# Block two's feed-forward stages: one gate and up pair in two as seven block products over token halves

### Which function is being tuned?

```python
def swiglu(x, w_gate, w_up, w_down):
    return (jax.nn.silu(x @ w_gate) * (x @ w_up)) @ w_down

def second_block(x, ...):
    for l in range(DEPTH):                      # DEPTH = 2
        x = layer_norm(ALPHA * x + 0.5 * swiglu(x, ffn1_w_gate[l], ffn1_w_up[l], ffn1_w_down[l]), ...)
        ...
        x = layer_norm(ALPHA * x + 0.5 * swiglu(x, ffn2_w_gate[l], ffn2_w_up[l], ffn2_w_down[l]), ...)
    return x
```

### Which lines change?

A gate piece and an up piece are the two rows of a 2 x 2 matrix of weight blocks, whose columns are the lower and the upper half of the 1024 inputs. The tokens are a 2 x 2 matrix too: halves of the inputs by halves of the 512 tokens. The product of the two is 8 block products; the change makes it from 7, with sums of weight blocks and of token blocks as operands, and sums of the products behind it. A block product is 4 blocks of 128 x 128, three matmuls of 256 tokens each. This is done for gate 1 and up 1 (slots 2 and 3) of every round but a stage's first: `SEVEN_AT` gives 3, 4 and 3 rounds in the three parts. TensorE makes slots 0 and 1 as before.

- Four sums of token blocks are made once a stage by VectorE (`token_sums`), their high parts by ScalarE.
- Four sums of weight blocks are made for each seven-product by GpSimd (`weight_sums`), their high parts by ScalarE, their low parts by VectorE.
- The high parts of slots 2 and 3 are made by ScalarE, the low parts by VectorE, for the round that is about to use them; of slot 3 the upper half alone.
- The products lie in halves of `scp[0]`, `scp[1]`, `spare` and `outp`. VectorE adds them up into a gate and an up result in `evac` and `raw`; ScalarE's silu is behind the gate's sum.
- The loops over rounds on TensorE, ScalarE and VectorE are written out.

The diff, cut to its core:

```diff
+HALF_K = PIECE // 2
+SUMS = 4
+SUM_ORDER = (0, 2, 1, 3)
+SEVEN_AT = [[1 if part == 0 else 0, r_gu] for part, r_gu in enumerate(R_GU)]
...
+            def seven(rnd, gp, count):          [TensorE]
...
+                def one(n, half, high, low, x_high, x_low):
+                    to = seven_banks[n][:, halves[half]]
+                    for k in range(SLOTS):
+                        w = slice(k * P, (k + 1) * P)
+                        pe.matmul(to, high[:, w], x_high[:, k, :], start=k == 0, stop=False)
+                        pe.matmul(to, high[:, w], x_low[:, k, :], start=False, stop=False)
+                        mm = pe.matmul(to, low[:, w], x_high[:, k, :], start=False, stop=k == SLOTS - 1)
+                    return mm
...
+                pe.wait_ge(evacuated[1], gp)
+                pe.wait_ge(split_done, rnd * SLOTS + 3)
+                one(0, 0, wH[:, g, lower], wL[:, g, lower], quarter(opH, 0, 0), quarter(opL, 0, 0))
+                one(0, 1, wH[:, g, upper], wL[:, g, upper], quarter(opH, 1, 0), quarter(opL, 1, 0)
+                    ).then_inc(pieces_done, 1)
+                pe.wait_ge(split_done, rnd * SLOTS + SLOTS)
+                pe.wait_ge(t_low, (count // SEVENS + 1) * SUMS)
+                one(1, 0, wH[:, u, upper], wL[:, u, upper], *tokens(3)).then_inc(pieces_done, 1)
+                summed(1, 1, 0, *tokens(0))
+                summed(2, 0, 2, *tokens(2))
+                summed(2, 1, 1, *tokens(1)).then_inc(late_sevens, 1)
+                summed(3, 0, 3, quarter(opH, 1, 1), quarter(opL, 1, 1)).then_inc(late_sevens, 1)
...
-                    with pe.Fori(1 if part == 0 else 0, r_gu) as r:
-                        four(r + rounds, r * 2 + gps)
+                    for r in range(*SEVEN_AT[part]):
+                        for j in range(2):
+                            group(j, r + rounds, gps if r == 0 else r * 2 + gps - 1)
+                        seven(r + rounds, r * 2 + gps, count)
+                        count += 1
...
+                def seven_highs(rnd):               [ScalarE]
+                    for slot, cols in ((2, slice(0, PIECE)), (3, upper)):
+                        act.wait_ge(w_loaded[slot], rnd * 16 + 16)
+                        act.wait_ge(pieces_done, (rnd - 1) * SLOTS + (slot + 1))
+                        copy(wH[:, slot, cols], wraw[:, slot, cols]).then_inc(s_high, 1)
+                    for n, i in enumerate(SUM_ORDER):
+                        act.wait_ge(s_summed, seven * SUMS + (n + 1))
+                        copy(sumH[:, i, :], space[:, 28 + i, :]).then_inc(s_high, 1)
...
+                for i in range(SUMS):
+                    act.wait_ge(t_summed, seven // SEVENS * SUMS + (i + 1))
+                    copy(tokens_of(scaledH, i), tokens_of(squares, i)).then_inc(t_high, 1)
...
+                def token_sums():                   [VectorE]
+                    sums = [tokens_of(squares, i) for i in range(SUMS)]
+                    if biased_at is not None:
+                        dve.wait_ge(x_biased, biased_at)
+                    dve.tensor_tensor(sums[0], quarter(xT, 0, 1), quarter(xT, 0, 0), ALU.subtract).then_inc(t_summed, 1)
...
+                    for i in range(SUMS):
+                        dve.wait_ge(t_high, seven // SEVENS * SUMS + (i + 1))
+                        dve.tensor_tensor(tokens_of(scaledL, i), sums[i], tokens_of(scaledH, i).bitcast(F32),
+                                          ALU.subtract).then_inc(t_low, 1)
...
+                def weight_sums(rnd):               [VectorE]
+                    dve.wait_ge(s_summed, (seven + 1) * SUMS)
+                    for slot, cols in ((2, slice(0, PIECE)), (3, upper)):
+                        dve.wait_ge(s_high, highs + (slot - 1))
+                        dve.tensor_tensor(wL[:, slot, cols], wraw[:, slot, cols], wH[:, slot, cols].bitcast(F32),
+                                          ALU.subtract).then_inc(split_done, 1)
+                    dve.drain()
+                    for n, i in enumerate(SUM_ORDER):
+                        dve.wait_ge(s_high, highs + (n + 3))
+                        dve.tensor_tensor(sumL[:, i, :], sums[i], sumH[:, i, :].bitcast(F32), ALU.subtract
+                                          ).then_inc(s_low, 1)
...
+                def seven_hidden(r):                [VectorE]
+                    dve.wait_ge(first_copied, seven + 1)
+                    dve.tensor_tensor(gate_sum[:, halves[0]], p2_, first_seven, ALU.add)
+                    dve.wait_ge(late_sevens, seven * 2 + 1)
+                    dve.tensor_tensor(mid2, p6, first_seven, ALU.add)
+                    dve.drain()
+                    dve.tensor_tensor(mid4, p5, mid2, ALU.add)
+                    dve.tensor_tensor(mid3, p7, mid2, ALU.add)
+                    dve.drain()
+                    dve.wait_ge(late_sevens, seven * 2 + 2)
+                    dve.tensor_tensor(gate_sum[:, halves[1]], p3, mid4, ALU.add).then_inc(gate_summed, 1)
+                    dve.tensor_tensor(up_sum[:, halves[0]], mid3, p4, ALU.subtract)
+                    dve.tensor_tensor(up_sum[:, halves[1]], p5, mid3, ALU.add)
+                    dve.drain()
+                    gated_hidden(r, 1, up_sum)
...
                     if part == 0:
+                        token_sums()
                         for j, src in enumerate((acc[1], trp[1])):
                             hidden(0, j, src)
+                    for r in range(*SEVEN_AT[part]):
+                        weight_sums(r + rounds)
+                        hidden(r, 0, acc[1])
+                        seven_hidden(r)
+                        seven += 1
+                        if r == r_gu - 1:
+                            split(r + rounds, 2)
+                            split(r + rounds, 3)
...
+            def weight_sums(rounds, seven):         [GpSimd, for every seven of a stage, behind the stage's begin]
+                        for slot in (2, 3):
+                            pool.wait_ge(w_loaded[slot], (r + rounds) * 16 + 16)
+                        if seven > 0:
+                            pool.wait_ge(late_sevens, seven * 2)
+                            pool.wait_ge(s_low, seven * SUMS)
+                        pool.tensor_tensor(sums[0], u[:, lower], u[:, upper], ALU.add).then_inc(s_summed, 1)
+                        pool.tensor_tensor(sums[2], g[:, lower], u[:, lower], ALU.subtract).then_inc(s_summed, 1)
+                        pool.drain()
+                        pool.tensor_tensor(sums[1], sums[0], g[:, lower], ALU.subtract).then_inc(s_summed, 1)
+                        pool.drain()
+                        pool.tensor_tensor(sums[3], g[:, upper], sums[1], ALU.subtract).then_inc(s_summed, 1)
```

More of the change, by code:

```diff
@@ L135 @@
 GATE_LOW = 32
+HALF_K = PIECE // 2
+SUMS = 4
+SUM_ORDER = (0, 2, 1, 3)
+SEVEN_AT = [[1 if part == 0 else 0, r_gu] for part, r_gu in enumerate(R_GU)]
+SEVENS = sum(last - first for first, last in SEVEN_AT)
 A_ORDER = ("c s w g p0 p1 C0 C1 v0 C2 C3 q0 C4 C5 k0 C6 C7 v1 "
@@ L546, in emit, with quarter, tokens_of @@
         halves = (slice(0, SEQ // 2), slice(SEQ // 2, SEQ))
+        def quarter(a, i, j):
+            return a[:, i * SLOTS:(i + 1) * SLOTS, halves[j]]
+        def tokens_of(a, n):
+            return a[:, 2 * n:2 * n + 2, :].rearrange("p a s -> p (a s)").rearrange("p (k s) -> p k s", k=SLOTS)
+        lower, upper = slice(0, HALF_K), slice(HALF_K, PIECE)
+        seven_banks = [scp[0], scp[1], spare, outp]
+        first_seven, mid2, mid3, mid4 = (rows[:, i, h] for i in range(2) for h in halves)
         var_banks = (scp[1], spare)
@@ L639, in four, with down @@
                     group(j, rnd, gp, n, hi, lo, ready if j == 0 else None)
-            def down(rounds, gps, hids, n):
+            def down(rounds, gps, hids, n, held=None):
                 for r in range(R_DOWN):
-                    four(r + rounds, r * 2 + gps, n, hidH, hidL,
-                         (lambda k: (hid_ready, hids + k + 1)) if r == 0 else None)
+                    for j in range(SLOTS):
+                        group(j, r + rounds, held if held is not None and r == 0 and j < 2 else r * 2 + gps, n,
+                              hidH, hidL, (lambda k: (hid_ready, hids + k + 1)) if r == 0 and j == 0 else None)
@@ L1180, in neighbourhood, with ffn @@
                 finish(pe, pe_end)
-            def ffn(split, rounds, gps, hids, m):
+            def ffn(split, rounds, gps, hids, m, count):
                 for part, (r_gu, n) in enumerate(zip(R_GU, PARTS2)):
@@ L1660, in ffn @@
                             gate(0, j, src)
-                    with act.Fori(1 if part == 0 else 0, r_gu) as r:
-                        for j in range(2):
-                            gate(r, j, acc[0])
+                    for r in range(*SEVEN_AT[part]):
+                        seven_highs(r + rounds)
+                        gate(r, 0, acc[0])
+                        seven_gate(r + rounds)
+                        seven += 1
```

(7 more changed lines are left out.)

100 lines of the change are left out of this document (76 added, 24 removed).

### What did one profiled run look like?

One profiled execution on the slowest core, in us unless ns is written; L12 is line 12 of the kernel. 1 busy time (PEld: TensorE's weight loads), 2 busy tenths in 40 slices (PEclk: granted clock), 3 DMA queues, 4 the chain that ended last, 5 costly groups with the idle time before them and its releaser, 6 DMA issues.

```text
span 3218.7 us, 41650 instructions
## 1 busy us (share of the span) xinstructions
PE 3158.9 (98%) x14512; PEld 2523.6 (78%) x14512; DVE 2003.9 (62%) x3096; ACT 771.5 (24%) x1508; POOL 271.5 (8%) x226
## 2 busy tenths in 40 slices
PE   8999999999999999999999999999999999999998
PEld 6766888887668888888887788888888887788887
DVE  7677655676776555645457765445645477764546
ACT  5576100035761000100014330001200044320003
POOL 2100000021000000200011410001000013200001
PEclk9999999999999999999999999999999999999999
DMA  6211322233113222222222222222223222222232
GB/s 245 85 59 60 101 98 94 96 130 99 53 60 101 94 95 98 88 99 96 98 91 98 67 85 95 96 97 91 93 94 99 89 94 88 76 89 98 92 98 71
DMA packets 86878, 301.96 MB, mean 94 GB/s; under 512 B 9387, under 2 KB 10155, under 8 KB 86488
## 3 DMA queue, kind: packets, MB, share of 16 engines
q1 hardware_dynamic: 81300, 287.68, 26.9%
q10 hardware_dynamic: 5444, 12.52, 1.2%
HBM read 298.03 MB, written 6.06 MB: 94 GB/s over the span
## 4 chain that ended last, share of the span: by engine, by line
PE 91%; DVE 4%; ACT 2%; issue 2%; DVEq 1%; DMA 0%; ACTq 0%; SPq 0%
PE acc L628 20%; PE acc L627 20%; PE acc L629 20%; PE acc L791 2%; PE acc L1089 2%; PE acc L1091 2%; PE acc L1090 2%; PE acc L793 2%; PE acc L792 2%; PE acc L732 2%; PE acc L731 2%; PE acc L730 2%; PE outp L1020 1%; PE score L982 1%; PE trans L994 1%
## 5 line engine op out<-in xcount | busy, mean ns | idle before, releaser
L1782 DVE TENSOR_TENSOR wL<-wraw,wH 128x1024 fp32r<-128x1024 f32 x412 | 524.2, 1272 | 31.3 <-issue 0.6
L627 PE MATMUL acc<-opH,wH 128*128 128x512 f32 x1280 | 497.9, 389 | 0.0
L628 PE MATMUL acc<-opL,wH 128*128 128x512 f32 x1280 | 497.9, 389 | 0.0
L629 PE MATMUL acc<-opH,wL 128*128 128x512 f32 x1280 | 497.9, 389 | 0.0
L627 PE MATMUL acc<-hidH,wH 128*128 128x512 f32 x1072 | 417.0, 389 | 0.0
L628 PE MATMUL acc<-hidL,wH 128*128 128x512 f32 x1072 | 417.0, 389 | 0.0
L629 PE MATMUL acc<-hidH,wL 128*128 128x512 f32 x1072 | 417.0, 389 | 0.0
L1777 DVE CAST wH<-wraw 128x1024 fp32r<-128x1024 f32 x412 | 294.4, 714 | 173.3 <-PE acc L629 115.2
L1653 ACT ACTIVATE big<-acc 128x512 f32<-128x512 f32 x84 | 50.5, 601 | 1162.1 <-PE acc L629 1156.0
L627 PEld LDWEIGHTS acc<-opH,wH 128*128 128x128 f32 x1280 | 240.3, 188 | 49.9
L628 PEld LDWEIGHTS acc<-opL,wH 128*128 128x128 f32 x1280 | 240.3, 188 | 49.9
(11 more groups left out here) (379 smaller groups left out, 5013.6 us busy)
## 6 DMA issues: line engine op xcount, KB each, us to landing
wraw<-in_weights SPq DMA_DIRECT2D x507, 512.0 KB, 3.3
wraw<-in_weights SPq DMA_DIRECT2D x32, 384.0 KB, 3.0
big<-bias_scratch ACTq DMA_DIRECT2D x10, 512.0 KB, 3.5
big<-in_par ACTq DMA_DIRECT2D x2, 1536.0 KB, 6.6
bias_scratch<-bias_rows SPq DMA_DIRECT2D x8, 320.0 KB, 8.2
big<-in_x SPq DMA_DIRECT2D x4, 512.0 KB, 9.0
mixT<-bias_scratch ACTq DMA_DIRECT2D x2, 1024.0 KB, 5.1
out_x<-big SPq DMA_DIRECT2D x8, 256.0 KB, 2.3
```

The source lines that it names most:

```text
L627: pe.matmul(accum[:, :], wH[:, slot, w], hi[:, k, :], start=k == 0, stop=False)
L628: pe.matmul(accum[:, :], wH[:, slot, w], lo[:, k, :], start=False, stop=False)
L629: mm = pe.matmul(accum[:, :], wL[:, slot, w], hi[:, k, :], start=False, stop=k == n - 1)
L1782: dve.tensor_tensor(wL[:, slot, :], wraw[:, slot, :], wH[:, slot, :].bitcast(F32), ALU.subtract).then_inc(split_done, 1)
```

### What were the times without the change?

| | us |
|---|---|
| median of 3 runs (lowest to highest) | 3219.59 (3219.03 to 3222.15) |
| the profiled execution, by its own time | 3220.46 |
| its span in the profile | 3218.7 |
| TensorE matmuls busy | 3158.9 (98%) |
| TensorE weight loads busy (they run beside matmuls) | 2523.6 (78%) |
| VectorE busy | 2003.9 (62%) |
| ScalarE busy | 771.5 (24%) |
| GpSimd busy | 271.5 (8%) |
| DMA | 301.96 MB, mean 94 GB/s |

### What happened to the run time?

New time over old: 1.0025, so close to no change.

The changed kernel takes **3228.45 us** (median of 8, 3225.86 to 3230.07), the kernel before in the same session 3219.74 (8 runs). The ratio is 1.0025, interval 1.0016 to 1.0035; the forecast was 3224.0, in a range of 3203 to 3238. The profiled execution took 3226.49, at a span of 3224.7 and a mean clock of 0.991 (before 3220.46, 3218.7 and 0.996).

The account below looks back on a forecast made before the run. TensorE, busy 98% of the span, was taken as the bound. Terms -35.6 + 29.1 + 2.5 + 6.8 + 1.6 gave +4.4 us: 3224.9 profiled, 3224.0 as a median, range 3203 to 3238.

Parts of the forecast that it names:

- Products: TensorE's 40 gate/up pairs: 84 matmuls at 119 ns, 9.99 us in place of 10.88, gaining 35.6 us in all.
- other than 119 ns: Sign that the prediction is wrong: matmuls of 256 columns in the changed profile take a time other than 119 ns.
- Steady round: Repeating rounds of 20.9 us: VectorE has 2.5 us to spare, TensorE stays the bound, adds and sums cost nothing.
- rival 3: Rounds that follow another of their part: VectorE becomes the bound, +31 us on top of the forecast, 3255; chance 0.14.
- Openings: Start of each stage: token sums delay VectorE's first split, TensorE stands 9.7 us in three stages (+29.1), first stage +2.5.
- Rival 2: Stage starts: token sums delay the split, GpSimd's sums do not stand in the way; stalls 3 x 5.1, 3207.7 us; chance 0.13.
- rival 1: Stage starts hidden: the seven-product gains what it counts for, only ends of parts cost; -34, 3185.6 us; chance 0.06.
- Clock: TensorE at granted clock 0.50 after three stalls of 9.7 us: 2.25 us each, +6.8; bounds 0 and 8.4, or 11.
- Ends of parts: First down group waits for the last hidden tile: 0.4 us late in the last part, +1.6 us for four stages.
- Sum: Whole kernel: -35.6 + 29.1 + 2.5 + 6.8 + 1.6 = +4.4 us, no difference that a measurement can tell.

Follow-up runs that it names:

- the control: Changed kernel without VectorE's token subtractions and low parts and ScalarE's high parts, input tiles used instead, output not the reference's: 3189.4 us, 0.9899 to the kernel before.
- the reordered opening: Changed kernel with one token subtraction before the first split (first stage all four), token low parts after the second hidden tile: 3200.1 us, 0.9934 to the kernel before.

### Why was the prediction right?

The mechanism was right: the steady rounds gain, the openings and the clock behind them take it back. That the sum came so near is in part luck, as the last three points say.

- **Products.** -35.6 predicted, -31 measured. The mis-sized term is the pitch: 119 ns was read off eight matmuls, 84 in a row run at 120.2. It is the largest error of the sum (4 us), inside the bounds given; by the letter of the prediction's own signs ("other than 119 ns") it was wrong here, by 1%. The Trainium skill's formula (TensorE: Matmul & The Clock Gate, Back-to-back issue gap) gives 109 ns for 256 columns and 56 for 128; the Trainium skill adds there that a weight load counts in a stream, and states 81 ns at 128 columns for one. Here they ran at 120 and 112: slower than the formula, as the Trainium skill says of a stream with loads, but at neither of its figures.
- **Steady round.** VectorE was to be done with the half gate sum at 17.1 of a round and to have 2.5 us to spare; it was done at 17.0 and waited 2.7. That this cover is real was shown by the added adds: two fit, about 3 us of GpSimd's time, three do not. So rival 3 was false, and the margin of 2.5 us was about right, though not its place: slot 2, which I had ready at 7.9 against 10.9, is what ends first.
- **Openings.** 9.7 us x 3 + 2.5 = 31.6 predicted, 9.3 x 3 + 2.4 = 30.4 measured, released by VectorE's low part as said. The turns with GpSimd were put at 4.6 a stall; taking GpSimd away gave 3.8. Rival 2 is thereby excluded. The stalls themselves exclude rival 1, whose 3185.6 is near what the control reached (3189.4) once the openings cost nothing. That a VectorE instruction with two SBUF inputs contends with a GpSimd one that reads SBUF is the Trainium skill's rule too (SBUF — State Buffer, Who interferes with whom); the trace agrees, 1.22 against 2.15.
- **Clock.** +6.8 predicted from two rows of other stages; 2.2, 2.1 and 2.8 by the windows behind the three stalls, 7.1, and 7 by the run that kept TensorE at work. The size was a middle between bounds of 0 and 11 us, and the stalls of the other runs (below) show no fixed price, so its closeness is luck.
- **Ends of parts.** +1.6 predicted. The weight load of the last hidden tile waits for VectorE's low part by 0.22 us in each of four stages, 0.9 in all, but the matmuls lose less. TensorE in the second stage of the changed kernel:

```profile
2225.42 0.46 PE L654 MATMUL acc<-hidH,wH 128*128 128x512 f32 x1
2225.72 0.40 PE L655 MATMUL acc<-hidL,wH 128*128 128x512 f32 x1
```

  These starts are 0.30 apart in place of 0.227: 0.3 us in four stages.
- **Sum.** +4.4 predicted, +6.0 between the profiled executions, +8.7 (5 to 11) between medians. The products were 4 us too good, the openings and the ends of parts 1.2 and 1.3 too dear, and 1.2 of the gain between the profiled executions lies ahead of block two: the errors cancel in part. Of the directions, same had the larger chance (0.42) and slower the smaller (0.33); the ratio of 1.0025 lies just above the 0.2% that divides them, its interval (1.0016 to 1.0035) on both sides. The change is slower than the kernel before, by about what a measurement of it can tell; the forecast named the other side of that line as the likelier.

### What carries over to other kernels?

The gain of a change that shortens a loop body by 4% can be lost whole in the prologue that it needs: cost the first pass by itself, by what the bound engine waits for there, and put the prologue where the loop already gives its engine slack, even if one pass must then go the old way. Work given to an idle GpSimd is not free to VectorE: at an opening four adds of 512 columns held it up by 3.8 us, about 1 us each, where VectorE ran casts or instructions with two SBUF inputs. An instruction that read one SBUF tensor and one in PSUM was not lengthened beside GpSimd (0.41 us at 1967.65, as without it). And below 256 columns a float32r matmul with its own weight load gets hardly cheaper (112 ns at 128 columns, 120 at 256, 227 at 512).

### What did the runs show that I had not expected?

- The clock does not follow from the length of a stall alone. Three stalls of 9.3 us were each followed by work at a granted clock of 0.5, and a wait of 1.87 us was in another stage; but 28 waits of 2.4 us, in the run with four more adds, were followed by 1.00 in all but six cases, and of the three of 2.6 us in the reordered opening one was followed by some 4 us at 0.57. Here is the window behind the one of those 28 that is shown above (2002.98):

```profile
2005.00:2010.00 5.00, 5.00 (x44) 5.00 (x43) 4.76 (x8) 0.39 (x1) 0.00 (x0) 1.00 0.58 196
```

  What decides it stays open.
- A floor of 112 ns for a matmul with a weight load, in sight of the 120 ns that the change runs at: the list's 0.19 us a load had said nothing of it.
